# Modulation tiles spread anew over two layers of an eight-core diffusion backbone, and two weight loads asked for behind half of x

**Profile.** How to read it: one execution, slowest core, us unless ns; L and a number is a source line. 1 busy time by engine, 2 the same in 40 slices (tenths; PEclk the granted TensorE clock), 3 DMA queues, 4 the chain that set the end, 5 groups by cost and what they waited for, 6 DMA issues and landing times.

```text
span 2846.4 us, 28749 instructions; the slowest of 8 cores (2791.0 to 2846.4 us)
## 1 busy us (share of the span) xinstructions
PE 2291.4 (81%) x10128; PEld 1002.8 (35%) x10128; DVE 1726.3 (61%) x2086; ACT 1236.7 (43%) x1139; POOL 78.4 (3%) x151
## 2 busy tenths in 40 slices
PE   0646458899796989998999988989989954557995
PEld 0212123344342434443444433434434421222442
DVE  4789976545454466566457764777556658855103
ACT  1667746732221143264305323522554338854412
POOL 0000000000000000000000000000000000000000
PEclk9778778999998999999999999999999977778997
DMA  9541494667696823228784433443334421034431
GB/s 261 167 104 45 96 262 94 123 135 140 133 209 168 208 52 60 45 53 207 198 222 74 74 56 66 81 83 72 70 57 74 74 45 30 3 58 110 80 73 62
DMA packets 64059, 300.79 MB, mean 106 GB/s; under 512 B 7072, under 2 KB 7200, under 8 KB 45616
## 3 DMA queue, kind: packets, MB, share of 16 engines
q0 software_dynamic: 21056, 151.10, 30.9%
q1 hardware_dynamic: 42864, 147.87, 15.7%
HBM read 428.94 MB, written 21.04 MB: 158 GB/s over the span
## 4 chain that ended last, share of the span: by engine, by line
PE 57%; DVE 11%; ACT 11%; DMA 10%; issue 9%; SPq 2%; DVEq 0%; ACTq 0%; POOLq 0%
PE ps L588 53%; DMA arena<-wmodT 9%; DVE arena L1867 2%; ACT arena L968 1%; DVE arena L1471 1%; DVE arena L1340 1%; PE ps L600 1%; PE ps L610 1%; SPq L2240 1%; SPq L2164 1%; PE ps L715 1%; ACT arena L1261 1%; DVE arena L1430 1%; DMA arena<-xT 1%; DVE arena L1477 1%
## 5 line engine op out<-in xcount | busy, mean ns | idle before, releaser
L588 PE MATMUL ps<-arena 128*128 128x512 bf16 x9632 | 2186.1, 389 | 472.6 <-ACT arena L1222 190.0
L588 PEld LDWEIGHTS ps<-arena 128*128 128x128 bf16 x9632 | 953.8, 100 | 1698.9 <-issue 629.1
L1340 DVE SCALAR_TENSOR_TENSOR arena<-arena 128x1024 f32<-128x1024 f32 x192 | 231.4, 1221 | 261.1 <-DMA arena<-wmodT 260.1
L1430 DVE SCALAR_TENSOR_TENSOR arena<-ps,arena 128x1024 f32<-128x1024 f32 x112 | 142.3, 1281 | 332.7 <-PE ps L588 332.7
L937 ACT ACTIVATE arena<-arena 128x1024 f32<-128x1024 f32 x64 | 66.6, 1055 | 569.5 <-DVE arena L1430 563.1
L1008 ACT ACTIVATE arena<-ps,arena 128x1024 bf16<-128x1024 f32 x96 | 106.3, 1112 | 184.4 <-PE ps L588 146.8
L1867 DVE SCALAR_TENSOR_TENSOR arena<-arena 128x1024 f32<-128x1024 f32 (+1 forms) x96 | 157.3, 1639 | 8.1
L2159 POOL DMA_DIRECT2D arena<-wstream x141 | 75.0, 532 | 2675.7 <-PE ps L588 2587.0
L941 ACT ACTIVATE arena<-arena 128x1024 bf16<-128x1024 f32 x48 | 50.7, 1055 | 221.0 <-DVE arena L1430 221.0
L1477 DVE TENSOR_TENSOR arena<-arena 128x1024 f32<-128x1024 f32 x112 | 130.8, 1218 | 0.0
L1471 DVE TENSOR_TENSOR arena<-arena 128x1024 f32<-128x1024 f32 x112 | 130.6, 1218 | 0.0
(11 more groups left out here) (197 smaller groups left out, 1457.9 us busy)
## 6 DMA issues: line engine op xcount, KB each, us to landing
arena<-wstream POOLq DMA_DIRECT2D x141, 1024.0 KB, 8.7
arena<-wmodT SPq DMA_DIRECT2D x176, 512.0 KB, 8.7
arena<-wmodT SPq DMA_DIRECT2D x4, 2048.0 KB, 41.7
arena<-xT SPq DMA_DIRECT2D x16, 512.0 KB, 21.2
xsp<-arena SPq DMA_DIRECT2D x8, 512.0 KB, 20.1
xcsp<-arena SPq DMA_DIRECT2D x8, 512.0 KB, 2.7
hfsp<-arena SPq DMA_DIRECT2D x8, 512.0 KB, 2.9
arena<-xcsp SPq DMA_DIRECT2D x8, 512.0 KB, 11.4
```

The source lines that it names most:

```text
L588: ins = e.matmul(PS[p][:, b], lhsT=ws[i], rhs=xs[i][:, b], start=(i == 0), stop=(i == n - 1))
L1340: e.scalar_tensor_tensor(out=wm, in0=wm, scalar=1.0, in1=SB, op0=ALU.mult, op1=ALU.mult, accum_out=MODL[l][:, n:n + 1]).then_inc(*modp.up( ...
L1430: e.scalar_tensor_tensor(out=xa, in0=PS[bank[key]], scalar=der(l, 'z1s' if first else 'z2s', mo), in1=xa, op0=ALU.mult, op1=ALU.add).then_ ...
```

**Starting point.**

| what | value |
|---|---|
| median of 3 runs | 2822.47 us (2811.28 to 2833.36) |
| the profiled execution's own time | 2847.8 us |
| its span, on the slowest core (core 2) | 2846.4 us |
| spans of the 8 cores | 2791.0 to 2846.4 us |
| PE busy | 2291.4 us, 81% of the span |
| DVE busy | 1726.3 us, 61% |
| ACT busy | 1236.7 us, 43% |
| POOL busy | 78.4 us, 3% |
| DMA queues' packets, share of 16 engines | q0 (GpSimd, weights) 30.9%, q1 (SyncE, the rest) 15.7% |
| read from HBM | 428.94 MB |

**Task.**

```
mod = silu(cond) @ w_mod[i] + b_mod[i]              # (6 * 1024) numbers per condition
sh1, sc1, g1, sh2, sc2, g2 = split(mod, 6)
h   = x * (1 + sc1) + sh1
out = mixer_i(h)        # layers 0, 3: RG-LRU; layer 1: gated short convolution; layer 2: pooling
x   = layer_norm(ALPHA * x + g1 * out)
h   = x * (1 + sc2) + sh2
f   = square(relu(h @ w1 + b1)) @ w2 + b2           # 1024 -> 4096 -> 1024
x   = layer_norm(ALPHA * x + g2 * f)
```

**Change tried.**

**Tiles.** Two more buffers are added to `MODBUF` (5 and 6, in `HID[12..15]`), with two semaphores. The table gives the phases other tiles:

| phase | before | after |
|---|---|---|
| `down` (0,1) | layer 1: 0 to 13, two per unit | layer 1: 0 to 7, one per unit |
| `up` (0,0) | layer 1: 14 to 47 (34) | layer 1: 8 to 35 (28) |
| `down` (0,0) | layer 2: 0 to 27, four per unit | layer 1: 36 to 47, layer 2: 0 to 14 (27), four per unit |
| gated convolution | none | layer 2: 15 to 28 (14), two at each n from 6 to 12 |
| `up` (1,1) | layer 2: 28 to 47, layer 3: 0 to 9 (30) | layer 2: 29 to 47, layer 3: 0 to 10 (30) |
| `down` (1,1) | layer 3: 10 to 37 (28) | layer 3: 11 to 39 (29) |
| `down` (2,1) | layer 3: 38 and 39 | none |
| `up` (3,0) | layer 3: 40 to 47 | the same |

Since layer 1's last 12 tiles now come in `down(0,0)`, what `next_mods(0)` did before that phase is split: the vectors from tiles 0 to 23 are derived before it, those from 24 to 47 behind it. Waits that guard buffers follow the tiles.

**Weights.** In the ring's order the block-diagonal weights move from the first to the third place, and the second load (the gate weights) waits until `X[0][7]`, the last tile of x's first half, has arrived. POOL's second `BDW` load waits for VectorE's and TensorE's last use of the pooling buffers in place of tile (3, 39).

```diff
-    MODBUF = [WM, f32(HID_LO + 30 * 2048, HT), f32(HID_LO + 28 * 2048, HT), MEAN, RSTD]
+    MODBUF = [WM, f32(HID_LO + 30 * 2048, HT), f32(HID_LO + 28 * 2048, HT), MEAN, RSTD,
+              f32(HID_LO + 24576, HT), f32(HID_LO + 28672, HT)]
...
-    mods_at(MOD_PHASES[0], tiles(1, 0, 14), [k // 2 for k in range(14)], (0,))
-    mods_at(MOD_PHASES[1], tiles(1, 14, 48), sorted([k for k in range(1, 26)] + [k for k in range(1, 26, 3)]), (0, 1, 2))
-    mods_at(MOD_PHASES[2], tiles(2, 0, 28), [k // 4 for k in range(28)], (0, 3, 4))
-    mods_at(MOD_PHASES[3], tiles(2, 28, 48) + tiles(3, 0, 10),
+    mods_at(MOD_PHASES[0], tiles(1, 0, 8), range(8), (0,))
+    mods_at(MOD_PHASES[1], tiles(1, 8, 36), sorted([k for k in range(1, 26)] + [6, 13, 20]), (0, 1, 2))
+    mods_at(MOD_PHASES[2], tiles(1, 36, 48) + tiles(2, 0, 15), [k // 4 for k in range(27)], (0, 3, 4))
+    mods_at(MOD_PHASES[3], tiles(2, 15, 29), [6 + k // 2 for k in range(14)], (5, 6))
+    mods_at(MOD_PHASES[4], tiles(2, 29, 48) + tiles(3, 0, 11),
             sorted([k for k in range(1, 26)] + [3, 8, 13, 18, 23]), (0, 1, 2))
-    mods_at(MOD_PHASES[4], tiles(3, 10, 38), [k // 4 for k in range(28)], (0, 3, 4))
-    mods_at(MOD_PHASES[5], tiles(3, 38, 40), (4, 5), (0,))
+    mods_at(MOD_PHASES[5], tiles(3, 11, 40), [k // 4 for k in range(29)], (0, 3, 4))
...
-    ring_plan += [('bd', 0)] + w_in(0, 1024, 0, 1536, 512)
+    ring_plan += w_in(0, 1024, 0) + [('bd', 0)] + w_in(0, 1536, 512)
...
             if (ln, h) == (1, 0):
-                e.wait_ge(*modp.at((2, 27)))
+                e.wait_ge(*modp.at((2, 14)))
             if (ln, h) == (3, 1):
-                e.wait_ge(*modp.at((3, 37)))
+                e.wait_ge(*modp.at((3, 39)))
...
         def last_half(l, side):
             up(l, 0, side)
             run_out(side)
-            next_mods(l)
+            mod_sum(1, 0, 24)
+            derive_op1(1)
+            derive_branch(1)
+            derive_second(0)
             for mo in range(C):
                 z_add(2 * l + 1, 0, mo)
                 mods_in('down', l, 0, mo)
+            mod_sum(1, 24, 48)
+            derive_h(1)
+            derive_x(1)
             return norm(2 * l + 1, 0)
...
                 if h == 0:
+                    if c == 6:
+                        e.wait_ge(*modp.at((2, 28)))
                     both(l, c)
+                mods_in('sc', 1, 0, n)
...
         for g, what in enumerate(ring_plan):
+            if g == 1:
+                e.wait_ge(*x_in[0][7].at(0))
...
             if g == REST_WEIGHTS_LATE:
-                e.wait_ge(*modp.at((3, 39)))
+                e.wait_ge(*bdv.at('x'))
+                e.wait_ge(*yrec.at((2, 7, 0)))
...
-            if phase == ('down', 2, 1):
-                e.wait_ge(*yrec.at((2, 7, 0)))
-                e.wait_ge(*bdv.at('x'))
+            if phase == ('sc', 1, 0):
+                e.wait_ge(*mm.at(('down', 0, 0, 7)))
```

More of the change, by code:

```diff
@@ L415, in tiles @@
         return [(l, n) for n in range(a, b)]
-    MOD_PHASES = [('down', 0, 1), ('up', 0, 0), ('down', 0, 0), ('up', 1, 1), ('down', 1, 1), ('down', 2, 1), ('up', 3, 0)]
-    mods_at(MOD_PHASES[0], tiles(1, 0, 14), [k // 2 for k in range(14)], (0,))
-    mods_at(MOD_PHASES[1], tiles(1, 14, 48), sorted([k for k in range(1, 26)] + [k for k in range(1, 26, 3)]), (0, 1, 2))
-    mods_at(MOD_PHASES[2], tiles(2, 0, 28), [k // 4 for k in range(28)], (0, 3, 4))
-    mods_at(MOD_PHASES[3], tiles(2, 28, 48) + tiles(3, 0, 10),
+    MOD_PHASES = [('down', 0, 1), ('up', 0, 0), ('down', 0, 0), ('sc', 1, 0), ('up', 1, 1), ('down', 1, 1), ('up', 3, 0)]
+    mods_at(MOD_PHASES[0], tiles(1, 0, 8), range(8), (0,))
[3 more added lines that the diff above has]
+    mods_at(MOD_PHASES[4], tiles(2, 29, 48) + tiles(3, 0, 11),
             sorted([k for k in range(1, 26)] + [3, 8, 13, 18, 23]), (0, 1, 2))
-    mods_at(MOD_PHASES[4], tiles(3, 10, 38), [k // 4 for k in range(28)], (0, 3, 4))
-    mods_at(MOD_PHASES[5], tiles(3, 38, 40), (4, 5), (0,))
+    mods_at(MOD_PHASES[5], tiles(3, 11, 40), [k // 4 for k in range(29)], (0, 3, 4))
     mods_at(MOD_PHASES[6], tiles(3, 40, 48), range(8), (0, 1, 2))
@@ L480, in build @@
     hf_in, bd_in = sig('hf_in', 16), sig('bd_in', 16)
-    wm_in = [sig(f'wm_in{s}', 16) for s in range(5)]
+    wm_in = [sig(f'wm_in{s}', 16) for s in range(7)]
     (silu, freq, sine, h_mod, gelu, rec, xcb, gate, decay, root, decn, relu, zsq, mean, rstd, hx, bgate, vpart, hpool,
@@ L784, in layer0 @@
         def layer0():
-            lru_both(0, take('bd'), lambda: None)
+            lru_both(0, None, lambda: None)
             out_first(1)
@@ L822, in lru_both @@
             gates(q, 0, gg)
+            if gb is None:
+                gb = take('bd')
             blocks(q, 0, gb)
@@ L1409, in derive_second @@
             e.wait_ge(*derv.at(('op1', l + 1)))
-            e.wait_ge(*derv.at(('A', l + 1)))
+            e.wait_ge(*derv.at(('A', l + 1 if l else 0)))
             e.tensor_tensor(out=der(l, 'ga2', 0, 8), in0=G, in1=op1n, op=ALU.mult)
@@ L1720, in layers_1_and_2 @@
                 z_add(5, 1, mo)
-                mods_in('down', 2, 1, mo)
             return with_tail(norm(5, 1))
```

**After the run.** Run time went down by 0.59%.

The changed kernel takes 0.9941 of the time of before, with an interval of 0.9912 to 0.9970 over the compared runs: 0.6% faster, 2806 us when set against the shown median of 2822.5. In a second comparison on another occasion it was 0.9888 (0.9842 to 0.9934), so the two intervals together reach from 0.3% to 1.6%. Executions in which a whole die ran at a lower clock are left out of these ratios, which is why they, and not raw medians, are quoted. The profiled execution took 2806.46, its slowest core 2804.6, against 2847.8 and 2846.4.

The account below looks back on a forecast made before the run. TensorE was held up by VectorE's queues of tile products waiting for transfers. 16.4 + 24 + 4 - 1 = 43.4 off 2847.8 gave 2804, 2797 us for a median execution; range 2780 to 2820, own case 2786 to 2808.

Parts of the forecast that it names:

- C: 13.39 us wait for the z sum at the gated convolution's start: one tile less gains 4, 9.4 stay; bounds 0, 13.4.
- the charge of 1 for `down` (1,1): 29 tiles for 28, the last behind the last z sum, delaying the norm's mean: cost 1 us (0 to 4).
- A: TensorE's 13.80 us wait for the z sum, one unit into `up` (0,0), goes: gain 16.4, bounds 13.8 and 18.
- B: TensorE's 23.86 us wait for the relu between `up` (0,0) and `down` (0,0) goes: gain 24, at best 25.8.
- Rival 2: B comes back as its transfers' pace falls to 4.02 us per tile, C's 4 go too: 2810; chance 0.16.
- The start, 0: Gate and block weights load behind x's first half, x's last tile lands no earlier: 0; bounds 0, -14, +5.
- Fourteen tiles into the convolution, 0: 18 us of tile work in the gated convolution fits VectorE's idle time: cost 0, upper bound 6.
- Rival 3: The gated convolution becomes the bound if tiles land there in 11.2 us: 2841, slower than before; chance 0.06.
- Layer 1's parameters, layer 2's tiles: Splitting the parameters around `down` (0,0): nothing, bounds -1 and +2; two tiles leaving a phase not bound by VectorE: nothing moves.
- From the profiled execution to the median: The profiled execution would end at 2804; a median one keeps some 13 us of waits and ends at 2797.
- L1008's longest wait under 4: Sign in the changed trace: TensorE's longest wait for the relu, before `down` (0,0), is under 4 us.
- A wait of 8 to 12 for L1430 at the start of the convolution on the slowest core: Sign in the changed trace: TensorE still waits 8 to 12 us for the z sum at the gated convolution.

Follow-up runs that it names:

- experiment 6: The changed kernel without any modulation tile of layers 1 to 3, a constant standing in: 0.9864 of before, 2786.6 us.
- experiment 2: Against the kernel before, start unchanged: `down` (0,1) has 8 tiles instead of 14, the 6 go into the gated convolution: 1.0000 of before.
- experiment 3: Against the kernel before, start unchanged: `up` (0,0) has 28 tiles instead of 34, the 6 go into the gated convolution: 0.9947 of before.
- 5: Experiment 2 with each weight load of `up` (0,0) bringing only half its group: 0.9892 of before.
- experiments 4: Against the kernel before, start unchanged: `down` (0,0) has one tile less (27), layer 2's late tiles go: 1.0008 of before.
- 10: The changed kernel measured and profiled once more: 0.9888 of before, spans 2772.6 to 2788.1 us.
- 7: The changed kernel with 12 tiles in `down` (0,1), through three buffers, and 24 in `up` (0,0): 0.9899 of before.
- experiment 8: The changed kernel with 12 tiles in `down` (0,1), 24 in `up` (0,0), 20 in the gated convolution, 24 in `up` (1,1): 0.9920 of before.
- experiment 1: The changed kernel with the weight order at the start undone and the tile layout kept: 0.9927 of before.
- Experiment 9: The kernel before, measured and profiled once more: 0.9999 of before, span 2799.1 us.
- experiment 12: The changed kernel with tiles 16 in `down` (0,1), 24 in `up` (0,0), 24 in `down` (0,0), 16 in convolution, 27 in `up` (1,1): 0.9860, 2784.9 us.

**Why the prediction was right, and where it was not.**

The forecast was 2797, 0.9% under the median; measured is 0.6% (0.3 to 0.9), then 1.1% (0.7 to 1.6). Size and side are right. The sum behind it is right only in part: C was undercounted by 9, the charge of 1 for `down` (1,1) did not come, and A and B were priced on cores that are not typical.

- **Where the time is lost.** Right: three waits of TensorE behind queues of tile products, A and B on one stretch and C at the start of the convolution. With the tiles taken out (experiment 6) they vanish, and with them 5 to 12 us of `up` (1,1), where the prediction counted no waits: 167.0 to 174.2 in the profile of before, 161.9 there.
- **A, 16.4.** The mechanism was right: the wait goes when `down` (0,1) has 8 tiles. On core 2 A and B together were to give 40.4, and its A-B stretch lost 40.2. But 16.4 is the price on a core with slow loads. A is 1.6 to 4.2 in the second profile of before, and A's part alone shows no gain in experiment 2, where the interval allows 0.25% or 7 us. Like cores lose 3 us by it, or 11 where loads are slow; which share of experiment 2's result is A's small usual size and which its five cores with slow loads stays open.
- **B, 24.** The mechanism was right and carries the gain (experiment 3). The size is a little off: 0 to 6.1 us are left instead of none. The pace of 3.67 was the mean of 33 steps on one core. The first 28 of its tiles ran from 761.4 to 863.8, 3.79 each, which would have used up the margin of 2 us; the eight cores now run between 3.2 and 3.9. Rival 2, the return of B at 4.02 per tile, is nearly what cores 0 and 3 show at 3.9 (its lateness comes to 761.4 + 104.5 + 1.2 - 860.05 = 7.0, not the 6.1 given). They ended at 2791.9 and 2790.1, though, and did not set the time.
- **C, 4, with 9.4 left.** Missed: nothing is left in the first profile of the changed kernel and 0.9 on one core in the second. The single tile is not shown to do it. With 28 tiles a wait C of 4 us or more was there on three of eight cores in the first profile of before, on none in the second, on one in experiment 2, on none in 3 and 5; with 27 on none in experiments 4 and 10, on two cores in 7, on one in 8. The step took the pace of 4.02 of one core for that of the kernel. What goes with C is slow ring loads, 6.5 us and more, on every core that has it; but six cores had such loads and a C of 2 us at most, so they are not the whole of it.
- **The start, 0.** Right, by the argument that the engines have no gap (88.17 against 87.10; experiment 1). The 7.2 us of a load was too high there: the two delayed loads took 11.7 us of core 4's engines together, between 50 and 100 us, 5.9 each.
- **Fourteen tiles into the convolution, 0.** Right, landing times of 4.2 and no new stop. Rival 3 needs more tiles than the change has (experiment 8).
- **Layer 1's parameters, layer 2's tiles, `down` (1,1).** No stop of TensorE appears at them. They were not tried one by one. `down` (1,1) was charged with 1 for its tile behind the last z sum. From its first z sum to that of `down` (1,0) it is 225.4 us on all eight cores of before and 225.4 after on cores 0 to 3 (226.5 to 226.7 on the four that had stretches at a granted clock of 0.81): 0, not 1.
- **From the profiled execution to the median.** The step knew that the waits vary and took half of them. Experiment 9 shows how far they vary: 11 us of waits against 51. The profiled pair, 2847.8 and 2806.5, shows 41 us of gain, near the sum's 43.4; the two ratios, times 2822.5, show 17 and 32. That the profiled pair comes so near the sum is therefore in part the luck of the draw, and in the forecast two errors work against each other: the 9.4 of C that did not stay, and A and B priced on a core with slow loads.
- **Signs named beforehand.** "L1008's longest wait under 4" failed on cores 0 and 3 (6.1, 5.9), and by the prediction's own text a B over 5 counts against it. "A wait of 8 to 12 for L1430 at the start of the convolution on the slowest core" failed. The others held.

The slowest core changed as well. Cores 2 and 1 were slow before for their waits; core 4 is the slowest after and has no wait over 0.8 in this stretch. What it lost to the clock, which the next section but one shows, no term of the sum had.

**What to carry to other kernels.**

Add up what the shared resource is asked for in each phase (here engine time of the tiles and of the weight loads) and set it against the phase's length. Work that can be spread is best spread so that every phase stays well below its limit, even where the loads are slow (6.8 us each on core 3 of experiment 12, without a wait): 24 tiles and not 27 or 28 here, where the waits come and go from one execution to the next. Before a wait is priced, look at it on all cores and in a second profile of the same kernel, and compare kernels on cores whose loads took the same time; one core of one execution gave A 13.8 us where the second profile has 1.6 to 4.2.

**What the runs showed of the hardware.**

**The same transfers land at different speeds.** The tiles of `up` (0,0) came at 3.2 to 3.9 us each on the eight cores of one execution of the changed kernel; on the kernel before, core 0 of experiment 9 needed 3.4 (34 tiles in 110.9 us) where core 2 of the first profile needed 3.67. With it goes the time that a ring load takes of the engines, 5.3 to 7.3 us for the same bytes; none of the runs shows why that differs.

**A granted clock of 0.81 on cores whose TensorE was busy.** Windows of the changed kernel, core 4, then core 1: length, busy us (instructions) of TensorE, of its weight loads, VectorE, ScalarE and GpSimd, granted clock, DMA share, GB/s.

```profile
785.00:790.00 5.00, 5.00 (x21) 2.07 (x19) 3.39 (x5) 1.11 (x1) 0.00 (x0) 0.81 0.92 176
...
1240.00:1400.00 160.00, 155.94 (x678) 69.13 (x690) 91.01 (x142) 54.10 (x50) 5.80 (x11) 0.95 0.79 204
```

```profile
1240.00:1400.00 160.00, 155.12 (x712) 69.44 (x711) 89.73 (x140) 48.27 (x44) 5.81 (x11) 0.99 0.83 207
```

TensorE is busy throughout the five microseconds of the first row and gets 0.81 of full speed, between the two levels of 0.5 (1.2 GHz) and 1.0 (2.4 GHz) that the kernel shows elsewhere. Such stretches add up to 195 and 192 us on cores 4 and 5, to 70 on cores 6 and 7 and to 15 or none on cores 0 to 3, though all eight run the same program. In `up` (1,1) core 4 gets through 690 weight loads in the 160 us in which core 1 gets through 711, at nearly the same busy time. Its A-B stretch is 238.0 without any wait, 6.2 over the floor, and its `up` (1,1) 175.0 against 166 to 169 on cores 0 to 3. With 1.6 in the C stretch and 1.3 behind `down` (1,1), core 4 is 5 + 6 + 3 = 14 us behind core 1 in these places, of the 24.4 between them. It was 3 behind before these, and loses the last 7 in small steps after 1560 us. The cores go in pairs: the first profile of before has 50 and 51 us of it on cores 0 and 1 alone, and experiment 9 has 97 and 98 on cores 4 and 5 alone. The second profile of the changed kernel has none of it (2772.6 to 2788.1), experiment 12 has 98 us of it on cores 4 and 5, which ended at 2782.0 and 2775.5, within the spread of the others. What grants it, and why in one execution and not the next, no run here tells.
